# Adding the last expert block of each layer to x by one-hot products instead of a scatter

## What was changed

The blocks of a layer are scattered except the last one: GpSimd's loop runs `count - 1` times, and makes one gather fewer. x is fetched when the next-to-last scatter has landed; the number of scatters to wait for is the number of blocks so far less one for each layer. Before its loop VectorE builds, from the row numbers of the last block, a one-hot matrix of 128 rows by 640 tokens. After the last block TensorE multiplies it by `y_sb`, in two parts of 512 columns for each of the four latent tiles and four of 256 for the context tile, over a ring of four PSUM banks, and VectorE adds each part to x in SBUF. Then the tile is squared and normalised as before, with the additions one tile ahead of the normalising. The filler transposes between the layers become 8 before these products and 30 after, instead of 205; a square root on ScalarE is put before the wait for the scatters; and the weights of the next layer's attention are fetched after x has come back.

```diff
-KEEP_H2, KEEP_MASKS, KEEP_PLAN, KEEP_GATHER, KEEP_LAYER = 20, 36, 52, 28, 205
+KEEP_H2, KEEP_MASKS, KEEP_PLAN, KEEP_GATHER, KEEP_LAST, KEEP_LAYER = 20, 36, 52, 28, 8, 30
...
+            ring_v.plan(*[(l, "last", t, j) for t in range(TILES) for j in range(last_parts(t))])
...  # sync engine: before the attention weights
                     wait_expert_done(l - 1, EXPERTS - 1)
+                    for t in range(TILES):
+                        sp.wait_ge(x_returned[t], 16 * l)
                 load_attention_weights(l)
...  # GpSimd
-                with pool.Fori(0, count) as i:
+                with pool.Fori(0, count - 1) as i:
                     gather(start + i + (2 * l + 2))
...  # ScalarE: row statistics
-                        act.wait_ge(x_returned[t], 16 * l)
+                        ring_v.wait_empty(act, (l - 1, "last", t, last_parts(t) - 1))
...  # ScalarE: after the blocks
-                act.wait_ge(y_stored, (start + count) * 16)
+                nc.scalar.activation(stat[:, 63:64], eps_t[:, 0:1], ACT.Sqrt)
+                stored = act.value_load(blocks[l][0:1, 2 * EXPERTS + 1:2 * EXPERTS + 2], min_val=EXPERTS - 1, max_val=100)
+                act.wait_ge(y_stored, stored * 16)
                 act.sem_inc(act_passed, 1)
                 for t in range(TILES):
                     act.dma_start(x[:, t, :], x_dram[t * P:(t + 1) * P, :]).then_inc(x_returned[t], 16)
...  # VectorE: before its loop
+                step(nc.vector.tensor_copy(last_row, slot_rows[:, bass.ds(count - 1, 1)]))
+                step(nc.vector.tensor_scalar(last_place, con[:, C_BASE:N_CONST], last_row, None, ALU.add))
+                tt(hot_last, ramp.unsqueeze(1).broadcast_to([P, TILES, P]), last_place.unsqueeze(2).broadcast_to([P, TILES, P]), ALU.is_equal).then_inc(hot_last_ready, 1)
...  # VectorE: in its loop
-                    dve.wait_ge(y_stored, 16 * g)
+                    dve.wait_ge(y_stored, 16 * (stored + i))
...  # VectorE: after its loop
                 for t in range(TILES):
-                    normalise(l + 1, t)
+                    dve.wait_ge(x_returned[t], 16 * (l + 1))
+                    for j in range(last_parts(t)):
+                        cols = last_cols(t, j)
+                        bank = ring_v.take(dve, (l, "last", t, j))[:, 0:cols.stop - cols.start]
+                        tt(x[:, t, cols], x[:, t, cols], bank, ALU.add).then_inc(ring_v.empty, 1)
+                    if t >= 1:
+                        normalise(l + 1, t - 1)
+                normalise(l + 1, TILES - 1)
...  # TensorE: at the start of layer 1
-                    end = pe.value_load(blocks[l - 1][0:1, 2 * EXPERTS - 1:2 * EXPERTS], min_val=0, max_val=100)
-                    n_last = pe.value_load(blocks[l - 1][0:1, EXPERTS - 1:EXPERTS], min_val=1, max_val=5)
-                    pe.wait_ge(y_taken, end + n_last + 1)
-                    for s in (xT_act, xT_dve):
-                        pe.wait_ge(s, end + n_last + l)
-                    pe.sem_inc(pe_passed, 1)
                     keep_clock(KEEP_LAYER)
...  # TensorE: after the blocks of each layer
+                end = pe.value_load(blocks[l][0:1, 2 * EXPERTS - 1:2 * EXPERTS], min_val=0, max_val=100)
+                n_last = pe.value_load(blocks[l][0:1, EXPERTS - 1:EXPERTS], min_val=1, max_val=5)
+                for s in (xT_act, xT_dve):
+                    pe.wait_ge(s, end + n_last + (l + 1))
+                pe.sem_inc(pe_passed, 1)
+                keep_clock(KEEP_LAST)
+                pe.wait_ge(hot_last_ready, l + 1)
+                pe.wait_ge(y_taken, end + n_last + 1)
+                pe.sem_inc(pe_passed, 1)
+                for t in range(TILES):
+                    for j in range(last_parts(t)):
+                        cols = last_cols(t, j)
+                        bank = ring_v.open(pe, (l, "last", t, j))
+                        nc.tensor.matmul(bank[:, 0:cols.stop - cols.start], hot_last[:, t, :], y_sb[:, cols], start=True, stop=True).then_inc(ring_v.full, 1)
```

More of the change, by code:

```diff
@@ L76 @@
 C_FOLD = C_EARLIER + PER_GROUP * PER_GROUP
-N_CONST = C_FOLD + EXPERTS
+C_BASE = C_FOLD + EXPERTS
+N_CONST = C_BASE + TILES
 ADA_W = 2048
@@ L118, in shape_constants @@
     c[:, C_EARLIER:C_FOLD] = (m[None, :] < m[:, None]).reshape(-1)
-    c[:, C_FOLD:N_CONST] = p[:, None] % 32 == np.arange(EXPERTS)[None, :]
+    c[:, C_FOLD:C_BASE] = p[:, None] % 32 == np.arange(EXPERTS)[None, :]
+    c[:, C_BASE:N_CONST] = -P * np.arange(TILES)
     return c
@@ L187, in hybrid_step_kernel @@
         token_col, row_out = sb("token_col", 1, INT32), sb("row_out", 1, INT32)
-        blocks = [sb(f"blocks{l}", 2 * EXPERTS + 1, INT32) for l in range(DEPTH)]
+        blocks = [sb(f"blocks{l}", 2 * EXPERTS + 2, INT32) for l in range(DEPTH)]
         nbf = sb("nbf", 5 * 24)
@@ L272, in hybrid_step_kernel @@
         final_bc = bc[:, 1]
+        hot_last = H[:, 0:TOK].rearrange("p (t n) -> p t n", t=TILES)
+        last_row, last_place = H[:, TOK:TOK + 1], H[:, TOK + 8:TOK + 8 + TILES]
         TR = 2 * TILES
@@ L322, in hybrid_step_kernel @@
         x_stored, x_returned = sem("x_stored"), [sem(f"x_returned{t}") for t in range(TILES)]
+        hot_last_ready = sem("hot_last_ready")
         ctx_part_ready, row_gain_ready, blocks_ready = sem("ctx_part_ready"), sem("row_gain_ready"), sem("blocks_ready")
@@ L327, in hybrid_step_kernel, with last_parts @@
         ckv_out = sem("ckv_out")
+        def last_parts(t):
+            return 4 if t == LAT else 2
         for l in range(DEPTH):
@@ L354, in hybrid_step_kernel, with last_cols @@
             ring_v.plan((l, "slots"), (l, "table"), (l, "gates"))
+            ring_v.plan(*[(l, "last", t, j) for t in range(TILES) for j in range(last_parts(t))])
         def ada_buffer(q):
             return q if q < 8 else (q - 8) % 4
+        def last_cols(t, j):
+            return slice(j * D // last_parts(t), (j + 1) * D // last_parts(t))
         def unit_parts(u):
@@ L613, in _ @@
                 start = pool.value_load(blocks[l][0:1, EXPERTS:EXPERTS + 1], min_val=0, max_val=100)
-                count = pool.value_load(blocks[l][0:1, 2 * EXPERTS:2 * EXPERTS + 1], min_val=1, max_val=MAX_BLOCKS)
+                count = pool.value_load(blocks[l][0:1, 2 * EXPERTS:2 * EXPERTS + 1], min_val=EXPERTS, max_val=MAX_BLOCKS)
                 def gather(n):
@@ L832, in _ @@
                 act.wait_ge(plan_ready, l + 1)
-                start = act.value_load(blocks[l][0:1, EXPERTS:EXPERTS + 1], min_val=0, max_val=100)
-                count = act.value_load(blocks[l][0:1, 2 * EXPERTS:2 * EXPERTS + 1], min_val=1, max_val=MAX_BLOCKS)
+                start = act.value_load(blocks[l][0:1, EXPERTS:EXPERTS + 1], min_val=EXPERTS * l, max_val=100)
+                count = act.value_load(blocks[l][0:1, 2 * EXPERTS:2 * EXPERTS + 1], min_val=EXPERTS, max_val=MAX_BLOCKS)
                 def turn(n):
@@ L1280, in _ @@
                 step(tt(block_total[0:1, 0:1], block_total[0:1, 0:1], row(2)[0:1, EXPERTS - 1:EXPERTS], ALU.add))
+                step(nc.vector.tensor_scalar(blocks[l][0:1, 2 * EXPERTS + 1:2 * EXPERTS + 2], block_total[0:1, 0:1], -(l + 1.0), None, ALU.add))
                 dve.sem_inc(blocks_ready, 1)
@@ L1283, in _ @@
                 table_values(1, gate_of.rearrange("p r t -> p (r t)")).then_inc(gate_rhs_ready, 1)
-                start = dve.value_load(blocks[l][0:1, EXPERTS:EXPERTS + 1], min_val=0, max_val=100)
-                count = dve.value_load(blocks[l][0:1, 2 * EXPERTS:2 * EXPERTS + 1], min_val=1, max_val=MAX_BLOCKS)
+                start = dve.value_load(blocks[l][0:1, EXPERTS:EXPERTS + 1], min_val=EXPERTS * l, max_val=100)
+                count = dve.value_load(blocks[l][0:1, 2 * EXPERTS:2 * EXPERTS + 1], min_val=EXPERTS, max_val=MAX_BLOCKS)
+                stored = dve.value_load(blocks[l - 1][0:1, 2 * EXPERTS + 1:2 * EXPERTS + 2], min_val=EXPERTS - 1, max_val=100) if l else 0
                 def give_tokens(i):
@@ L1610, in logits @@
                     ring_a.wait_empty(pe, (l, "parts", t))
-                    nc.tensor.matmul(bank[:, 0:EXPERTS], parts, con[:, C_FOLD:N_CONST], start=True, stop=True).then_inc(ring_a.full, 1)
+                    nc.tensor.matmul(bank[:, 0:EXPERTS], parts, con[:, C_FOLD:C_BASE], start=True, stop=True).then_inc(ring_a.full, 1)
                 def project(t, j, a, b):
@@ L1673, in turn @@
                 def turn(n):
-                    pe.wait_ge(gathered, 16 * n + 16 * (l + 1))
+                    pe.wait_ge(gathered, 16 * n + 16)
                     for k in range(DK):
```

## The computation

```python
def grouped_moe(h, router_w, router_b, w_gate, w_up, w_down):
    ...
    hid = jax.nn.silu(jnp.einsum("nd,edf->nef", xt, w_gate)) * jnp.einsum("nd,edf->nef", xt, w_up)
    out = jnp.einsum("nef,efd->nd", hid * gates[..., None], w_down)
    return out.reshape(b, t, d)

def trunk_layer(x, ...):
    ...
    h2 = rmsnorm(x, p["norm2_g"]) * (1 + sc2) + sh2
    x = x + g2 * grouped_moe(h2, router_w, router_b, p["w_gate"], p["w_up"], p["w_down"])
    return x, ckv, k_rope
# after the last layer: y = rmsnorm(x, final_g)
```

## The kernel as it stood

| | before |
|---|---|
| median of 3 runs | 1297.95 us (1294.74 to 1301.09) |
| the profiled execution, its time | 1295.17 us |
| its span in the profile | 1293.3 us |
| mean granted TensorE clock in it | 0.975 |
| TensorE busy | 1206.0 us (93%) |
| VectorE busy | 673.9 us (52%) |
| ScalarE busy | 402.4 us (31%) |
| GpSimd busy | 189.7 us (15%) |
| scatter transfers on the chain that ended last | 17% of the span |

### Profiler output for the unedited kernel

The page is one execution under the profiler, slowest core; times in us unless marked ns, Lnnn a source line. Parts: engine busy times, 40 slices in busy tenths (PEclk is TensorE's granted clock), DMA queues, the critical chain, the costliest instruction groups (busy, mean ns, idle before and its releaser), DMA issues.

```text
span 1293.3 us, 18754 instructions
## 1 busy us (share of the span) xinstructions
PE 1206.0 (93%) x6876; PEld 803.3 (62%) x6877; DVE 673.9 (52%) x1373; ACT 402.4 (31%) x770; POOL 189.7 (15%) x181
## 2 busy tenths in 40 slices
PE   4899999899999899999989999999989999999991
PEld 1454555455544688888878555556654468888881
DVE  1365978465536623333332579786662763333333
ACT  3100214345534122333313002145563331332233
POOL 4000002150200012222220000023210001222221
PEclk9999999899899989999999999999989989999996
DMA  9983430856381649989895000103007164999966
GB/s 369 288 322 135 70 123 2 311 180 236 128 302 77 247 119 348 269 244 336 259 291 143 1 3 3 59 3 128 1 2 276 66 220 153 335 325 320 328 186 195
DMA packets 139387, 239.32 MB, mean 185 GB/s; under 512 B 23394, under 2 KB 106304, under 8 KB 133184
## 3 DMA queue, kind: packets, MB, share of 16 engines
q1 hardware_dynamic: 120736, 186.70, 42.5%
q0 software_dynamic: 11712, 28.73, 9.9%
q10 hardware_dynamic: 6880, 23.08, 4.5%
HBM read 216.10 MB, written 31.82 MB: 192 GB/s over the span
## 4 chain that ended last, share of the span: by engine, by line
PE 65%; DMA 21%; DVE 7%; issue 4%; ACT 2%; DVEq 1%; SPq 0%; POOLq 0%; ACTq 0%
PE ps L1342 33%; DMA x_rows<-region_proj,row_out 17%; PE ps L1616 11%; PE ps L1513 4%; PE ps L1368 3%; PE ps L1348 3%; DMA region_h<-in_w_ada 3%; PE ps L1537 3%; PE ps L1528 2%; DVE region_proj L1329 2%; PE ps L1514 1%; DVE region_h L873 1%; PE ps L1678 1%; ACT region_weights L751 1%; PE ps L1593 1%
## 5 line engine op out<-in xcount | busy, mean ns | idle before, releaser
L980 DVE SCALAR_TENSOR_TENSOR region_bc<-region_conv,vecs,region_bc 128x655 f32<-128x655 f32 x240 | 202.0, 904 | 0.9
L1342 PE MATMUL ps<-region_h,region_weights 128*128 128x128 f32 (+1 forms) x512 | 139.7, 434 | 1.5 <-ACT region_h L684 1.5
L1342 PEld LDWEIGHTS ps<-region_conv,region_weights 128*128 128x128 f32 x1088 | 124.0, 192 | 9.3 <-issue 7.2
L1342 PEld LDWEIGHTS ps<-region_conv,region_oq 128*128 128x128 f32 x1088 | 124.2, 192 | 8.1 <-issue 8.1
L1342 PE MATMUL ps<-region_conv,region_weights 128*128 128x128 f32 x1088 | 124.4, 275 | 1.8 <-DVE region_conv L1307 1.8
L1342 PE MATMUL ps<-region_conv,region_oq 128*128 128x128 f32 x1088 | 124.2, 275 | 0.0
L1342 PEld LDWEIGHTS ps<-region_h,region_weights 128*128 128x128 f32 x512 | 77.6, 191 | 65.5 <-issue 63.7
L873 DVE TENSOR_TENSOR region_proj<-ps,region_proj 128x128 f32<-128x128 f32 (+1 forms) x71 | 21.8, 307 | 151.6 <-ACT region_proj L846 140.9
L846 ACT ACTIVATE region_proj<-ps 128x128 f32<-128x128 f32 x68 | 18.9, 278 | 251.6 <-PE ps L1342 251.6
L1342 PE MATMUL ps<-region_oq 128*128 128x512 f32 (+2 forms) x304 | 94.2, 471 | 2.7 <-issue 2.1
L621 POOL DMA_INDIRECT region_conv<-h_rows,token_col x38 | 39.5, 1040 | 388.5 <-DVE token_col L1289 388.5
(11 more groups left out here) (240 smaller groups left out, 1688.6 us busy)
## 6 DMA issues: line engine op xcount, KB each, us to landing
region_h<-in_w_ada SPq DMA_DIRECT2D x26, 1024.0 KB, 4.9
region_oq<-in_w_ada SPq DMA_DIRECT2D x20, 1024.0 KB, 8.9
region_weights<-in_w_gate SPq DMA_DIRECT2D x16, 1024.0 KB, 8.7
region_weights<-in_w_up SPq DMA_DIRECT2D x16, 1024.0 KB, 13.4
region_weights<-in_w_down SPq DMA_DIRECT2D x16, 1024.0 KB, 15.2
region_oq<-in_w_gate SPq DMA_DIRECT2D x16, 1024.0 KB, 9.7
region_oq<-in_w_up SPq DMA_DIRECT2D x16, 1024.0 KB, 13.8
region_oq<-in_w_down SPq DMA_DIRECT2D x16, 1024.0 KB, 15.6
```

The costliest lines, as they stand in the source:

```text
L980: ins = nc.vector.scalar_tensor_tensor(acc[:, ct, :], zpad[:, ct, j:j + CONV_OUT], w, acc[:, ct, :], ALU.mult, ALU.add)
L1342: ins = nc.tensor.matmul(out, lhs(k), rhs(k), start=(k == 0), stop=(k == n - 1))
```

## A guess before measuring

The final block's scatter before x's return was taken to bound seam and end, with VectorE the limit after the change; 9.5 + 5.4 - 2.5 = 12.4 us off 1297.95 gave 1285.5 us, range 1280 to 1291.5.

## On the chip

New time over old: 0.9888, so faster.

| | before | changed |
|---|---|---|
| median of 4 runs | 1299.43 us (1294.74 to 1301.09) | 1283.62 us (1281.77 to 1286.46) |
| ratio of the times | | 0.9888, 95% interval 0.9861 to 0.9916 |
| span in the profile | 1293.3 us | 1279.8 us |
| mean granted TensorE clock | 0.975 | 0.984 |

The changed kernel is 1.1% faster. By the ratio that is some 14.5 us of 1299, between 11 and 18 by the interval; by the medians it is 15.8 us. It fell inside the forecast range of 1280 to 1291.5 us.

What follows compares the result with a forecast made beforehand.

Steps and rivals of the forecast that it cites:

- x would be fetched one scatter earlier in both places: Seam and end: x fetched from 672.3 and 1266.1 us, when the next-to-last scatter lands, instead of after the last.
- The end, 5.4 us: End of the kernel: last normalise finished near 1284.8 us instead of 1290.2, so 5.4 us gained.
- 14.5 us of VectorE: End: adding and normalising the five tiles of x needs about 14.5 us of VectorE, with 1.5 us normalising per tile.
- The seam, 9.5 us: Between the layers: x normalised near 689 us instead of 698.4, so 9.5 us gained.
- the landing of the first tile: Seam: first tile of x back at 676 us, after the next-to-last scatter lands at 672.3.
- The twelve and a half microseconds for the five tiles: Seam: adding and normalising the five tiles needs about 12.5 us of VectorE, about 1.4 us adding and 1.1 normalising per tile.
- VectorE becomes the limit: Seam and end: VectorE's additions and normalising, about 12.5 and 14.5 us, set the pace once the last scatter is gone.
- The clock, 2.5 us charged: Seam: TensorE in short bursts probably drops its clock, slowing layer 1's first transposes and products; 2 to 3 us charged.
- The sum of 12.4 us: Whole kernel: seam 9.5 plus end 5.4 less 2.5 for the clock, off the 1297.95 us median.
- the one-hot comparison hides: Start of each layer's expert blocks: the extra comparison hides behind the first block's products, with no time charged.
- Fetching the attention weights later: Seam: the attention weights start later but are needed much later, so no time was charged.

## Looking back

### Why the prediction was right

**The main cause.** The gain is the last scatter taken off the path. With the one-hot products, the missing last gathers and the shorter filler, but without the early table load and without holding the next layer's weights back, the kernel still took 1288.1 us against 1298.8, ratio 0.9905 (0.9882 to 0.9928): 12.3 us by the ratio, of the some 14.5 that the whole change gives. The shorter filler is not it: cut to 30 in the kernel before, it gave 1300.05 us, ratio 1.0004 (0.9978 to 1.003). From the last block's values to layer 1's first transposes the traces show 24.4 us before and 16.8 after, from layer 1's last values to the end 24.8 and 18.6, together 13.9 us less. It had been said that x would be fetched one scatter earlier in both places, and that is what happened: at the seam between the layers the fetch is issued 2.5 us before the last block's values are ready, where it used to be issued 8.6 us behind them; at the end 3.2 us before, where it was 7.1 behind.

The shares do not add up to the whole. The kernel before with everything of the change except its core (early table load, weights held back, no last gather, a filler of 165, and the last scatter still in) took 1292.24 us, ratio 0.9923 (0.9894 to 0.9952), 10 us by the ratio and 7.3 by the medians. What the core gives on top of that is 8.6 us by the medians and 9.0 by the distances in the traces; the two ratios differ by only 4.5 us, and their intervals overlap, so the times alone do not fix it.

**The end, 5.4 us.** It came out at 6.2. The five tiles were to take 14.5 us of VectorE; from the first addition at 1262.60 to the end of the last normalisation at 1276.71 they took 14.1, and VectorE was busy for 13.3 of them. The first addition waited for the first product, 1.35 us after the last values, and not for the fetch, which had been issued 4.6 us earlier.

**The seam, 9.5 us.** This term was oversized: 7.6 us by the distance from the values. The step that failed is the landing of the first tile. It was set 3.7 us after the next-to-last scatter's landing, near the 3.5 us that it takes at the end of the kernel; at the seam it took 6.5 us from the issue of the fetch (673.34 to 679.85). The queue of the weights still had the input projection's in it, the last of which were issued at 666.8 and took 19.6 us to land. The DMA view of 673 to 677 us of the changed kernel (queue, kind: packets, MB, share of the 16 engines) shows the weights' queue, q1, move 1.60 MB and the fetch's, q10, 0.02:

```profile
q1 hardware_dynamic: 746, 1.60, 104.2%
q10 hardware_dynamic: 6, 0.02, 1.6%
```

From then on the two queues take turns, packet by packet, as the same view of 677 to 683 us shows:

```profile
q10 hardware_dynamic: 376, 1.41, 59.2%
q1 hardware_dynamic: 374, 1.00, 43.0%
```

So what a busy queue cost the first tile was mainly the start: the fetch's first packets appear in the second after 676 us, some 3 us after its issue, and within 1.2 us of it (684 to 685, issued at 683.78) in the kernel before with the attention weights held back, where hardly anything else was in flight. No run moved the input projection's weights, so that they are the cause is read from these views and not tested.

The twelve and a half microseconds for the five tiles came out, 679.85 to 692.6 is 12.7, but not as 12.5 us of VectorE's work: it was busy for 10.7 of them. A tile took 2.2 us and not 2.5, and the rest went in a wait of 0.95 us for the second tile's fetch and in the last tile's square and square root, which nothing overlaps. That this sum fitted is in part luck.

**VectorE becomes the limit.** Shown at the end, and at the seam only just. With the last block left out altogether, so with no products and no additions, the kernel took 1276.45 us, ratio to the kernel before 0.9803 (0.9763 to 0.9843). The additions and products thus give back some 7 to 11 us by the times and 9.6 by the traces of what the removed scatter could bring. The chain of waits names the fetch of x for 11.9 us at the seam, and VectorE had waited for it only 3.99 and 0.95 us, for the first two tiles. But the fourth tile came at 686.60, 0.1 us after VectorE was free for it: quicker additions alone would soon have run into the fetch there.

**The clock, 2.5 us charged.** Not paid in the changed kernel: the granted clock was 1.00 from 672 to 708 us, while from 672 to 688 us TensorE was busy 2.8 to 3.6 us of each 4, in bursts of products. The charge was not groundless. Without the early table load and the hold on the weights the same bursts came out sparser (2.6 and 2.7 us busy in the two windows from 680 to 688 us) and the clock was 0.57 in the next, so that the 30 filler transposes took 4.4 us instead of 3.4; and in the kernel before with the filler cut to 30, TensorE idled some 21 us and the first transposes took 6.46 us instead of 3.72.

So the terms were off in opposite directions: 1.9 us too much at the seam, 0.8 too little at the end, and 2.5 charged for a clock that did not fall. The sum of 12.4 us lay 1.5 us below the 13.9 that the traces show and 2 below the 14.5 measured. That it lay so near is in part luck: the misses at the seam and in the clock cancel.

**What was taken to be free.** That the one-hot comparison hides is so: in layer 0 it ends at 467.9 us, and VectorE then waits 3.1 us for ScalarE. Fetching the attention weights later was said to cost nothing, which was right; that it could gain was not seen. In the kernel before, that hold alone is worth 3.6 us by the ratio, 0.9972 (0.9952 to 0.9993), and 4.4 by its trace: the weights were issued from 670.6 on, 12 us ahead of the fetch of x, and stood in front of it, as the DMA view of 682 to 685 us of that kernel shows (0.70 MB of weights, 0.03 of x, which was issued at 682.7). With the hold, the first tile was used 3.6 us after the issue instead of 6.5. In the changed kernel the hold is worth nothing that the times show (ratio 0.9883 without it, 0.9888 with it) and 0.6 us in the traces: the first tile is used 6.5 us after its issue either way, behind the input projection's weights. The gains are not a sum: both remove waiting from the same stretch. The view of before:

```profile
q1 hardware_dynamic: 2438, 0.70, 126.1%
q10 hardware_dynamic: 8, 0.03, 4.5%
```

The Trainium skill, "DMA: Bandwidth & Descriptors", section Specifications, gives 512 B as the smallest transfer for line rate. The trace agrees in direction: these weights come in rows of 384 and 256 B, and with little else in flight (692 to 696 us of the changed kernel) the engines show a share of 1.33 and 223 GB/s, where the fetch of x and the input projection's weights together moved 405 GB/s at a share of 1.03 (680 to 684 us). It does not show full rate at 512 B: from 662 to 664 us of the kernel before nearly all packets are the input projection's rows of 512 B, and they moved 283 GB/s.

**The table load.** ScalarE's switch to the square root takes 1.28 us in every trace here. The Trainium skill, "ScalarE activation tables: per-element evaluation and per-set limits", section What a function is on this engine, gives 1283 ns for it, and the trace agrees. Loaded ahead it falls into the wait for x. What that is worth was not measured by itself.

**What stays open.** How much of the gain would be left without the riders' share is known only to within the intervals above. The kernel before with all of them but not the core shows 4.9 us in the two stretches of its trace, against 7.3 by the medians; 1.8 of its span's 7.2 lie before layer 0's first scatter, where none of them has acted, so the difference between executions accounts for much of the rest (its single runs took 1287 to 1295 us, the kernel before 1294 to 1305). The missing last gather was never run by itself; the scatters beside it took as long with it as without (6.2 and 6.3 us the last, 9.0 and 9.5 the one before).

### What to carry to other kernels

When a serial chain of read-modify-write scatters ends a stage, and what follows needs all of it, the last link need not take the same road: fetch the result one link early and add the last contribution on chip while the fetch is in flight. Size the replacement by the engine that does it: here some 10 us of new additions and products stood against some 24 us that went, so the change kept about 60%. And before crediting such a change, look at what is in flight when the critical fetch is issued: a prefetch sitting in the DMA queues ahead of it cost some 4 us here, and holding it back was worth that even without the change.

### What the runs showed of the hardware

- A fetch issued while another queue was busy started late and then got its turn. Issued at 673.34 us behind 512 B to 2.7 KB rows of the other queue, it moved 0.02 MB until 677, and then 376 packets against 374. In the kernel before, behind rows of 384 and 256 B, it moved 0.03 MB in its first 2.3 us, and from 686 to 692 us 598 packets against 528: 2.19 MB against 0.13, as its packets are the larger ones. In both the first tile was used 6.5 us after the issue, against 3.6 with hardly anything else in flight.
- The granted clock stayed at 1.00 from 676 to 688 us in the changed kernel, where TensorE worked in bursts of 1.3 to 3.7 us with pauses of up to 1 us between them. After 20.9 us of idling it was 0.50, and transposes took 1.74 times as long.
